# Experts chosen tile by tile during the output projection, with the overflow table made in the expert loop

### Which function is being tuned?

```python
x = x + merged @ w_out
h = rmsnorm(x, norm_ffn)
glog = h @ w_rg + b_rg                                 # 4 groups
gsel = top_k(glog, 1); pg = softmax(glog)[gsel]
elog = (h @ w_re + b_re).reshape(-1, 4, 8)[gsel]       # 8 experts of the group
tv, ti = top_k(elog, 2); pe = softmax(tv) * pg
for e in range(32):
    y += comb[:, e] * ((silu(h @ e_gate[e]) * (h @ e_up[e])) @ e_down[e])
x = x + y
# then the per-layer embedding gate and the final norm
```

### What was edited?

Tiles are worked in the order 0, 1, 2, 4, 3. Each tile's choice (`choose`), the ranks of its rows (`count_ranks`), its marks (`mark_rows`) and its part of the table of the first 16 columns (`add_to_table`) are made between the products of the following tiles. The best values and their places come from the `max` and `max_index` instructions. ScalarE multiplies four of the five tiles by their norm factor. The columns for overflow rows are made behind the first products of the expert loop. The sync queue still loads slot 2 behind the stores of the normed rows, whose last tile is now one of 128 rows.

```diff
+TURNS = [0, 1, 2, 4, 3]
@@ scalar (mixer)
-        for n in range(NTILE):
+        for s, n in enumerate(TURNS):
...
+            if s < NTILE - 1:
+                act.wait_ge(rates_ready, s + 1)
+                nc.scalar.activation(HN[0:r, n, :], x0[0:r, n, :], ACT.Copy, scale=ss[0:r, n:n + 1]).then_inc(x_normed, 1)
@@ vector (mixer)
+        def choose(s):
+            n = TURNS[s]
+            r = ROWS[n]
+            experts_of, groups_of = Lg[0:r, n, 0:32], Lg[0:r, n, 32:40]
+            if s:
+                dve.wait_ge(RT.table_summed, s)
+                v.tensor_tensor(RT.table, RT.table, bank[3][:, 480:496], ALU.add)
+            dve.wait_ge(logits_ready, s + 1)
+            v.scalar_tensor_tensor(Lg[0:r, n, 0:36], bank[2][0:r, 36 * n:36 * n + 36], ss[0:r, n:n + 1], bias[0:r, :], ALU.mult, ALU.add).then_inc(logits_taken, 1)
+            dve.wait_ge(logits_taken, s + 1)
+            link(v.max(RT.group_max[0:r, n, :], groups_of))
+            link(v.max_index(RT.group_index[0:r], RT.group_max[0:r, n, :], groups_of))
+            link(v.tensor_copy(RT.group[0:r], RT.group_index[0:r, 0:1]))
+            link(v.tensor_scalar(RT.penalty[0:r], c2("group_of")[0:r], RT.group[0:r], -1e30, ALU.not_equal, ALU.mult))
+            link(v.tensor_tensor(RT.candidates[0:r], experts_of, RT.penalty[0:r], ALU.add))
+            link(v.max(RT.expert_max[0:r, n, :], RT.candidates[0:r]))
+            link(v.max_index(RT.expert_index[0:r], RT.expert_max[0:r, n, :], RT.candidates[0:r]))
+            link(v.tensor_copy(RT.number[0:r, n, :], RT.expert_index[0:r, 0:2]))
+            link(v.tensor_tensor(RT.chosen[0:r, n], ..., ALU.is_equal))
+            v.tensor_tensor(RT.both[0:r, n, :], RT.chosen[0:r, n, 0, :], RT.chosen[0:r, n, 1, :], ALU.add).then_inc(RT.choices_ready, 1)
...
+            for i in range(2):
+                v.tensor_scalar(RT.pair_hot[s % 2][0:r, i, :], c2("count32")[0:r, 0:E_PAIRS], RT.pair[0:r, n, i:i + 1], token, ALU.is_equal, ALU.mult)
+
+        def mark_rows(s):
...
+            dve.wait_ge(RT.ranks_ready, s + 1)
+            for i in range(2):
+                link(v.scalar_tensor_tensor(RT.unused[0:r], RT.chosen[0:r, n, i, :], 1.0, bank[3][0:r, 32 * n:32 * n + 32], ALU.mult, ALU.mult, accum_out=RT.rank[0:r, n, i:i + 1]))
+            for i in range(2):
+                last = v.tensor_scalar(RT.row_hot[s % 2][0:r, i, :], c2("row128")[0:r], RT.rank[0:r, n, i:i + 1], None, ALU.is_equal)
+            last.then_inc(RT.marks_ready, 1)
...
+        add_product(7)
+        mark_rows(3)
         take_x1(4)
         mean_square(4)
-        take_logits(3)
-        norm_tile(4)
-        take_logits(4)
+        invert_root(4)
+        norm_last_tile()
+        choose(4)
+        mark_rows(4)
@@ tensor (mixer)
+        project(6)
+        count_ranks(2)
         turn_x1(3)
-        project_sample(range(KD // 2, KD)).then_inc(w_out_product, 2)
+        project(7, range(0, KD // 2))
+        add_to_table(2)
         route(3)
+        project(7, range(KD // 2, KD))
+        count_ranks(3)
         turn_x1(4)
+        add_to_table(3)
         route(4)
+        count_ranks(4)
+        add_to_table(4)
@@ vector (experts): the choice for all tiles at once is gone
+        dve.wait_ge(RT.table_summed, NTILE)
+        v.scalar_tensor_tensor(idxT[:, 0:E_PAIRS], bank[3][:, 480:496], float(UNUSED), RT.table, ALU.add, ALU.add).then_inc(S["table_ready"], 1)
...
         take_x(0)
+        choice_weights()
+        finish_plan()
+        dve.wait_ge(S["overflow_summed"], 1)
+        v.tensor_scalar(idxT[:, E_PAIRS:], bank[3][:, 496:512], float(UNUSED), None, ALU.add).then_inc(S["plan_ready"], 1)
@@ tensor (experts)
             gate_up(b)
+            if b == 0:
+                overflow_table()
```

More of the change, by code:

```diff
@@ L97 @@
 HT2_AT = HN_AT + NTILE * D
+STATE_AT = HT2_AT + 2 * D
 NARENA = C_AT + SLOT
@@ L122, in room, with __init__, take @@
         return take
+class Routing:
+    def __init__(self, arena, shared, consts, ints):
+        self.state = arena.at(STATE_AT, [P, 1024])
+        place = [0]
+        def take(n):
+            x = self.state[:, place[0]:place[0] + n]
+            place[0] += n
+            return x
+        self.chosen = take(320).rearrange("p (n i e) -> p n i e", n=NTILE, i=2)
+        self.both = take(160).rearrange("p (n e) -> p n e", n=NTILE)
+        self.before_tile = [consts("count0")] + [take(32) for _ in range(NTILE - 1)]
+        self.group_max = take(40).rearrange("p (n x) -> p n x", n=NTILE)
+        self.expert_max = take(40).rearrange("p (n x) -> p n x", n=NTILE)
+        self.number, self.pair, self.rank = [take(10).rearrange("p (n i) -> p n i", n=NTILE) for _ in range(3)]
+        self.penalty, self.candidates, self.unused = take(32), take(32), take(32)
+        self.group = take(1)
+        self.table = take(E_PAIRS)
+        self.pair_hot = [take(32).rearrange("p (i c) -> p i c", i=2) for _ in range(2)]
+        self.group_gap = take(20).rearrange("p (n x) -> p n x", n=NTILE)
+        self.expert_gap, self.group_sum = take(5), take(5)
+        marks = arena.room(STATE_AT + 1024, STATE_AT + 1536)
+        self.row_hot = [marks([P, 2, P]) for _ in range(2)]
+        self.group_index, self.expert_index, self.pair_index = ints[:, 48:56], ints[:, 56:64], ints[:, 0:2]
+        self.choices_ready, self.ranks_ready, self.marks_ready, self.table_summed = (shared[n] for n in ("choices_ready", "ranks_ready", "marks_ready", "table_summed"))
 def mixer(nc, a, o, arena, PB, PQ, bank, kept, shared):
@@ L887, in norm_tile, with norm_last_tile, take_x1 @@
+        def norm_last_tile():
+            n = TURNS[-1]
+            r = ROWS[n]
             v.tensor_scalar(HN[0:r, n, :], x0[0:r, n, :], ss[0:r, n:n + 1], None, ALU.mult).then_inc(x_normed, 1)
-        def take_x1(n):
+        def take_x1(s):
+            n = TURNS[s]
             r = ROWS[n]
             for q in range(2):
[L892 to L895, removed]
+                dve.wait_ge(x_turned, 2 * NTILE + 2 * s + q + 1)
+                if s >= 2:
+                    dve.wait_ge(logits_ready, s - 1)
+                v.tensor_tensor(hT2[s % 2][:, 4 * q:4 * q + 4, 0:r], bank[q].rearrange("p (k t) -> p k t", k=4)[:, :, 0:r],
@@ L906, in vector @@
         link(v.memset(Lg, 0.0))
[L907 to L919, removed]
+        v.memset(Lg[:, :, 36:40], -3e38)
+        link(v.memset(RT.state, 0.0))
+        add_product(0)
+        add_product(1)
+        add_product(2)
+        mean_square(0)
+        invert_root(0)
+        take_x1(0)
+        add_product(3)
+        choose(0)
+        add_product(4)
+        mean_square(1)
+        invert_root(1)
+        take_x1(1)
+        mark_rows(0)
+        add_product(5)
+        choose(1)
+        mean_square(2)
+        invert_root(2)
+        take_x1(2)
+        mark_rows(1)
         add_product(8)
         add_product(9)
+        choose(2)
+        add_product(6)
+        mean_square(3)
+        invert_root(3)
+        take_x1(3)
+        mark_rows(2)
+        choose(3)
+        add_product(7)
+        mark_rows(3)
         take_x1(4)
         mean_square(4)
-        take_logits(3)
-        norm_tile(4)
-        take_logits(4)
+        invert_root(4)
+        norm_last_tile()
+        choose(4)
+        mark_rows(4)
     def tensor(pe):
@@ L1225, in project @@
                 pe.wait_ge(x1_ready, g - 3)
-            for k in range(KD):
+            for k in ks:
                 last = pe.matmul(bank[4 + g % 4], merged[:, k, n * P:n * P + P], WO[:, k, 512 * q:512 * q + 512], start=(k == 0), stop=(k == KD - 1))
-            last.then_inc(w_out_product, 1)
+            if KD - 1 in ks:
+                last.then_inc(w_out_product, 1)
         def project_sample(ks):
@@ L1244, in turn_x1, with route, count_ranks, add_to_table @@
                 last.then_inc(x_turned, 1)
-        def route(n):
+        def route(s):
+            n = TURNS[s]
             r = ROWS[n]
-            pe.wait_ge(x_turned_taken, 2 * NTILE + 2 * n + 2)
-            if n >= 2:
-                pe.wait_ge(logits_taken, n - 1)
+            pe.wait_ge(logits_taken, s)
             for k in range(KD):
-                last = pe.matmul(bank[2 + n % 2][0:r, 36 * n:36 * n + 36], hT2[n % 2][:, k, 0:r], wr[:, k, :], start=(k == 0), stop=(k == KD - 1))
+                if k % 4 == 0:
+                    pe.wait_ge(x_turned_taken, 2 * NTILE + 2 * s + k // 4 + 1)
+                last = pe.matmul(bank[2][0:r, 36 * n:36 * n + 36], hT2[s % 2][:, k, 0:r], wr[:, k, :], start=(k == 0), stop=(k == KD - 1))
             last.then_inc(logits_ready, 1)
+        def count_ranks(s):
+            n = TURNS[s]
+            r = ROWS[n]
+            pe.wait_ge(RT.choices_ready, s)
+            pe.wait_ge(logits_taken, s + 1)
+            pe.matmul(bank[3][0:r, 32 * n:32 * n + 32], c2("ones")[:, 0:r], RT.before_tile[s], start=True, stop=False)
+            pe.wait_ge(RT.choices_ready, s + 1)
```

(152 more changed lines are left out.)

115 lines of the change are left out of this document (48 added, 67 removed).

### Where does the old version spend its time?

How to read it: one execution, slowest core, us unless ns; L and a number is a source line. 1 busy time by engine, 2 the same in 40 slices (tenths; PEclk the granted TensorE clock), 3 DMA queues, 4 the chain that set the end, 5 groups by cost and what they waited for, 6 DMA issues and landing times.

```text
span 929.4 us, 10982 instructions
## 1 busy us (share of the span) xinstructions
PE 827.6 (89%) x4638; PEld 527.4 (57%) x4638; DVE 328.7 (35%) x543; ACT 158.8 (17%) x287; POOL 117.1 (13%) x154
## 2 busy tenths in 40 slices
PE   4998999999998988999999993699988879789996
PEld 3886888788886877467784552243333323234442
DVE  4126775489102423518231227221110101105423
ACT  3215141100003320023001011011110010113322
POOL 0000556100300040300000000201101010011100
PEclk9999999999998998799999996599998999989998
DMA  9220222212421020132718626299999999977010
GB/s 264 75 68 24 79 80 69 68 47 75 136 72 45 2 58 14 28 70 64 301 28 361 272 89 250 93 384 421 420 420 419 421 420 421 420 286 285 23 45 28
DMA packets 71757, 165.99 MB, mean 179 GB/s; under 512 B 7834, under 2 KB 48102, under 8 KB 59413
## 3 DMA queue, kind: packets, MB, share of 16 engines
q1 hardware_dynamic: 65661, 151.52, 43.2%
q0 software_dynamic: 6048, 13.77, 5.0%
HBM read 155.41 MB, written 17.90 MB: 186 GB/s over the span
## 4 chain that ended last, share of the span: by engine, by line
PE 84%; issue 5%; DVE 5%; ACT 3%; DMA 1%; POOL 1%; SPq 0%; POOLq 0%; DVEq 0%; ACTq 0%
PE PB L984 37%; PE PB L1889 14%; PE PQ L1897 6%; PE PQ L1997 6%; PE PQ L1227 6%; PE PB L1882 2%; PE PB L1971 2%; PE PQ L1053 1%; PE PQ L1201 1%; DMA arena<-in_x_prompt 1%; PE PB L1172 1%; PE PQ L1233 1%; PE PB L1252 1%; PE PB L1912 1%; PE PB L1118 1%
## 5 line engine op out<-in xcount | busy, mean ns | idle before, releaser
L984 PE MATMUL PB<-arena 128*128 128x272 f32 x1472 | 348.5, 399 | 6.7 <-ACT arena L550 1.8
L984 PEld LDWEIGHTS PB<-arena 128*128 128x128 f32 x1472 | 280.7, 193 | 71.5 <-ACT arena L550 3.7
L1889 PE MATMUL PB<-arena 128*64 128x512 f32 x512 | 129.5, 664 | 27.8 <-issue 25.6
L1889 PEld LDWEIGHTS PB<-arena 128*64 128x64 f32 x512 | 44.4, 151 | 101.6 <-issue 101.0
L1780 DVE TENSOR_TENSOR arena<-arena,PB 128x256 f32<-128x256 f32 x16 | 6.7, 421 | 198.4 <-ACT arena L1584 198.4
L1897 PE MATMUL PQ<-arena 128*64 128x512 f32 x256 | 58.4, 598 | 1.1 <-ACT arena L1588 1.1
L1227 PE MATMUL PQ<-arena 128*128 128x512 f32 x128 | 56.2, 594 | 1.6 <-DVE arena L869 1.6
L1997 PE MATMUL PQ<-arena 128*128 128x512 f32 x128 | 56.4, 594 | 1.1 <-DVE arena L1688 1.1
L1513 POOL DMA_INDIRECT yd<-arena,idxT x16 | 16.0, 1001 | 209.5 <-ACT arena L1595 199.6
L1997 PEld LDWEIGHTS PQ<-arena 128*128 128x128 f32 x128 | 23.8, 190 | 29.9 <-issue 29.8
L1227 PEld LDWEIGHTS PQ<-arena 128*128 128x128 f32 x128 | 23.9, 190 | 29.8 <-issue 27.7
(11 more groups left out here) (335 smaller groups left out, 810.7 us busy)
## 6 DMA issues: line engine op xcount, KB each, us to landing
arena<-in_expert_gate SPq DMA_DIRECT2D x16, 2048.0 KB, 27.2
arena<-in_expert_up SPq DMA_DIRECT2D x16, 2048.0 KB, 33.0
arena<-in_expert_down SPq DMA_DIRECT2D x16, 2048.0 KB, 33.0
arena<-in_w_in SPq DMA_DIRECT2D x34, 512.0 KB, 4.1
arena<-in_x_prompt SPq DMA_DIRECT2D x8, 512.0 KB, 11.3
arena<-in_w_out SPq DMA_DIRECT2D x1, 4096.0 KB, 13.5
hd<-arena SPq DMA_DIRECT2D x8, 512.0 KB, 3.6
arena<-in_w_ple_gate SPq DMA_DIRECT2D x2, 2048.0 KB, 11.4
```

The lines of the kernel that those rows point to most:

```text
L984: last = pe.matmul(PB[n % 2][:, h, 0:HT], w, x[:, h * HT:(h + 1) * HT], start=(k == 0), stop=(k == len(ops) - 1))
L1889: last = pe.matmul(bank[2][64 * e:64 * e + 64, :].rearrange("p (q f) -> p q f", q=2), xgT[x][:, k, 64 * e:64 * e + 64], gu, start=(k == 0) ...
```

### How long did it take before?

| what | value |
|---|---|
| time, median of 3 runs | 929.97 us (929.72 to 930.95) |
| profiled execution, own time | 931.19 us |
| its span in the trace | 929.4 us |
| TensorE busy | 827.6 us, 89% |
| VectorE busy | 328.7 us, 35% |
| ScalarE busy | 158.8 us, 17% |
| mean granted TensorE clock | 0.944 of full speed |
| HBM read, written | 155.41 MB, 17.90 MB |
| transfers of expert weights, each of gate, up, down | 16 x 2 MB |

### What happened to the run time?

New time over old: 0.9961, so close to no change.

The kernel with the change takes 929.90 us (median of 20 runs, 924.72 to 937.30); the kernel before, run beside it, 933.42 us (median of 20, 929.04 to 937.89). The ratio is 0.9961, with a 95% interval of 0.9942 to 0.9980: 3.6 us faster, give or take 1.8. The profiled execution took 930.19 us, with a span of 928.4 us and a mean granted clock of 0.947.

The account below looks back on a forecast made before the run. The prediction took TensorE's projection, then VectorE's 74 small instructions one behind the other, as the two limits where the change acts. Sum: 930 - 11 (table) + 6 (gather) + 0.5 (overflow), about 925.5 us, between 919.5 and 929.5.

Parts of the forecast that it names:

- the first term of the sum, 930: Whole kernel before the change: the starting time in us from which the forecast's gains and costs were counted.
- The table comes 11 us earlier: Expert table behind the output projection: ready near 574 us instead of 585.1, with four tiles' choices moved under the projection.
- the last tile's stores would end at about the same moment: Behind the projection: stores of the last tile, now 128 rows, end about when the table is ready, near 574 us.
- the feared slow loop: Projection loop: small VectorE steps hold TensorE 1.5 us per tile, table gains only 4 us; 933 us; slower given 0.09.
- The crowded gather costs 6 us: First gathers: the third slot's 6.3 MB leave just ahead, so landing takes 10.5 us, not 3.5 to 4.25; about 6 us lost.
- What the first block gains should reach the end of the kernel whole: End of first expert block: it releases the weight loads that fill the DMA engines for the remaining experts; full gain kept.
- half a microsecond for the overflow table: Overflow matmuls behind the first block: cost perhaps half a microsecond, since the DMA stream has started by then.

### Why was the prediction right in direction and wrong in a step?

The forecast was 925.5 us from 929.97, 4.5 us faster, in a range of 919.5 to 929.5. Measured were 929.90 us against 933.42 us in the same series, a ratio of 0.9961 (0.9942 to 0.9980), or 3.6 us faster; a second series gave 0.9973 (0.9948 to 0.9997), 2.5 us. The direction holds, and the size of the first series is near. The absolute time lies 4.4 us above the forecast and 0.4 us above the range: 3.5 us of the 4.4 come from the first term of the sum, 930, which was a median of three runs and came out at 933.42 over twenty; the rest is the smaller gain. That the gain came so near is partly luck. In the trace the gather cost 1.5 us less than was forecast and the overflow table 4.4 us more, and counted from the first projection matmul the sixteenth block begins only 1.2 us earlier than before and the kernel ends 2.1 us earlier.

**Main cause.** The expert table is ready 10.4 us earlier, counted from the first projection matmul (585.14 - 489.48 = 95.7 before, 575.86 - 490.60 = 85.3 after), because four of the five tiles are now chosen under the output projection. The rows of the first expert pair land 5.7 us earlier, the first block of experts ends 5.8 us earlier, but the second only 0.9 us and the whole kernel 2.1 us earlier. What sets the end is when the expert weights can stream without a pause, and the change brings that forward by little: it closed most of the wait for the first block and opened a new one for the second, since with the overflow table between them the second block's products end 14.6 us after the first's, where they ended 9.7 us after them before.

**The table comes 11 us earlier: right**, with 10.4 us measured. That the last tile's stores would end at about the same moment was right too: they end at 576.1 us, 0.2 us behind the table. In the chain of waits TensorE runs without a gap from the first projection matmul at 490.60 to the last at 565.77, so the feared slow loop did not come.

**The crowded gather costs 6 us: right in mechanism, 4.5 us in size.** The third slot's weights leave just ahead of the gather, which then lands 8.79 us after it is asked for, where it took 4.25 us before the change; with that load held back until the first gather had landed it took 4.19 us, and the first block ended 5.6 us earlier. The Trainium skill, page "DMA: Bandwidth & Descriptors", section "Queues, rings and completion order", says that each DMA engine takes turns between the queues that have work for it. The traces agree with that, with 8.79 us beside the load and 4.19 us without it; the taking of turns itself is not seen in them.

**"What the first block gains should reach the end of the kernel whole", and half a microsecond for the overflow table, since the weight stream would have started by then: here it failed.** The end of the first block releases only the gate and up weights of the fourth pair, about 10 us of stream (from 599.2 us). The next load waits for the second block's products, and between the two blocks the change put the overflow table: 2.43 us of matmuls, and behind them a turning and products that ran partly at half clock (1.89 and 8.84 us, where 1.09 and 7.09 are taken at full clock). The second products end 14.6 us after the first, where they ended 9.7 us after them before: 4.9 us, not half a microsecond, and 10 us of weights do not bridge it. About half of the 4.9 us is the clock: with the first gather held back until the third slot was full, the same matmuls stood in the same place, the clock stayed at full, and the second products ended 12.1 us after the first. The half microsecond was worked out from no measured row; the kernel before marks its table in twenty passes of another shape (128 moving columns, a held operand of 32 columns), and they kept TensorE busy for 1.71 us at half clock. The rates of the DMA queues show the new hole. After the change, 40 slices of 1.4 us from 566 to 622 us:

```profile
GB/s 0 0 0 234 398 234 369 433 421 410 424 427 421 410 433 407 421 395 316 79 0 0 0 0 99 304 410 456 398 456 404 439 41 0 47 176 433 398 445 421
```

Before the change, 40 slices of 1.4 us from 560 to 616 us:

```profile
GB/s 0 0 0 6 143 219 398 433 415 433 427 415 445 415 445 398 94 0 0 9 193 214 202 167 0 190 9 0 0 0 0 0 181 404 445 415 433 421 421 363
```

Before, there was one long pause, broken by the gathers alone, and then the stream ran on without a break. After, the first pause is short, because the third slot's load and the gathers fill it, but from 610.8 to 615.0 us three slices are nearly empty again, and a fourth is not half full. From the first block's end to the sixteenth block's products it took 210.2 us before (324.6 - 114.4, both counted from the first projection matmul) and 214.8 after (323.4 - 108.6). With the matmuls of the overflow table left out it took 210.3 us (318.3 - 108.0), and the kernel ended 4.3 us earlier by this count than with them.

**The stream, not TensorE's blocks, sets the end.** With the overflow matmuls left out and the third slot held behind the gather at once, the second block's products ended 10.4 us earlier than in the changed kernel, but the sixteenth block began at 318.4, no earlier than with the overflow matmuls alone left out (318.3) or the slot alone held (317.3). With the first gather held back until the third slot was full, the table as early as ever (85.2 us after the first projection matmul), the kernel took 941.61 us, ratio 1.0106: the early table is worth only what it brings forward in the stream. Between 640 and 835 us TensorE stands idle ahead of nine blocks' products, 25.6 us in all before the change and 27.5 us after it, while the DMA engines are full (share 1.01 and 1.02 from 700 to 800 us).

**What stays open.** The repeated times tell the changed kernel from the kernel before, and the kernel with the gather held back from both, but not the other edits from the changed kernel. Leaving the overflow matmuls out gave a ratio of 0.9953 (0.9938 to 0.9968), which cannot be told from the changed kernel's 0.9961 and 0.9973; the 4.3 us are the difference of single traces counted from the projection, and the traced execution without these matmuls was the fastest of its six (924.38 us, median 927.24). Holding the third slot back gave 0.9935 (0.9913 to 0.9956), an interval that still overlaps the changed kernel's. With the overflow table made while the first gather was on its way, the second block's products ended 9.9 us after the first's, but it was 212.5 us from the first block's end to the sixteenth's products, 2.2 us more than with the matmuls left out, and no run shows why. Why the clock falls behind the overflow table was not tried by itself.

### What carries over to other kernels?

When a stage ends in a stream of loads with few slots, count what each event releases: one block's end here releases 10 us of weights, so the next event must come within 10 us, and work that is put between the two is paid for twice, in TensorE's time and in an idle queue. Bulk loads that are asked for just ahead of a short transfer on the critical path should wait for it when the slot they fill is not needed yet; here that let the sixteenth block begin 6.1 us earlier, counted from the first projection matmul. And where the stretch ahead of the change scatters by several microseconds, count trace times from the first instruction of the stage that was changed.

### What did the runs show of the hardware that was not expected?

In the changed kernel the granted clock fell to half while TensorE was busy: from 596 to 600 us it was 1.00 (2.4 GHz), from 600 to 602 us TensorE ran without a pause, most of it the twenty overflow passes of 16 columns, at a mean of 0.93, and from 602 to 608 us the clock was 0.50 (1.2 GHz). A second execution of the changed kernel did the same (second products 8.92 us). With the third slot's load held back until the first gather had landed, the clock fell later, between 603 and 606 us: the turning still took 1.10 us, TensorE then stood idle for 0.94 us ahead of the second products, and these took 8.69 us. With the first gather held back until the third slot was full, the same passes and the same 0.94 us were followed by 7.09 us of products at full clock; so the place alone does not decide it. Where no overflow passes stood behind the first block, in the two kernels with these matmuls left out, in the one with the table made under the first gather and in the kernel before, the second products took 7.09 us each time.

Twenty passes of 16 columns, sixteen of them over 128 rows and four over 32, took 2.43 us at full clock and 4.56 us at half: 0.12 and 0.23 us each, so narrow products are far from free.
